# First gate product: x loaded first, half of each weight tile multiplied unsplit, constants loaded last

**Trace summary.** One profiled execution on the slowest core, in us unless ns is written; L12 is line 12 of the kernel. 1 busy time (PEld: TensorE's weight loads), 2 busy tenths in 40 slices (PEclk: granted clock), 3 DMA queues, 4 the chain that ended last, 5 costly groups with the idle time before them and its releaser, 6 DMA issues.

```text
span 2933.7 us, 59424 instructions
## 1 busy us (share of the span) xinstructions
PE 2843.5 (97%) x23588; PEld 2652.5 (90%) x23588; DVE 1998.5 (68%) x3146; ACT 1360.3 (46%) x1940; POOL 168.2 (6%) x290
## 2 busy tenths in 40 slices
PE   6899999999999999999999999999989999999998
PEld 5899989999988888889999999987989999998886
DVE  7987798777787777784447557664676666665555
ACT  4555444533455555554445444233454444444444
POOL 0022001111100000010000000120000000000000
PEclk9999999999999999999999999999999999999999
DMA  9997557887766666675555555300545555555553
GB/s 402 381 325 249 188 177 253 295 280 271 264 218 208 211 211 211 219 240 187 187 187 168 173 155 158 115 19 22 169 144 172 183 182 182 183 185 187 186 186 143
DMA packets 393112, 592.23 MB, mean 202 GB/s; under 512 B 20560, under 2 KB 350416, under 8 KB 372880
## 3 DMA queue, kind: packets, MB, share of 16 engines
q1 hardware_dynamic: 369712, 518.32, 52.9%
q0 software_dynamic: 20480, 67.13, 6.5%
q10 hardware_dynamic: 2784, 4.85, 0.5%
HBM read 586.05 MB, written 4.19 MB: 201 GB/s over the span
## 4 chain that ended last, share of the span: by engine, by line
PE 87%; DVE 8%; DMA 3%; ACT 2%; issue 0%; ACTq 0%; SPq 0%; DVEq 0%; POOL 0%; POOLq 0%
PE bank L474 19%; PE bank L475 18%; PE bank L476 18%; PE bank L481 16%; PE bank L482 8%; PE bank L1366 3%; DVE wlo L408 2%; DVE work L2319 2%; DMA ring<-w_in_dram 1%; DMA work<-w_ada_turned_dram 1%; ACT whi L397 1%; DMA res<-xT_dram 0%; DVE mats L3021 0%; PE bank L825 0%; DVE hx L2796 0%
## 5 line engine op out<-in xcount | busy, mean ns | idle before, releaser
L408 DVE TENSOR_TENSOR wlo<-ring,whi 128x1024 fp32r<-128x1024 f32 x908 | 1087.1, 1221 | 466.6 <-ACT whi L397 465.4
L397 ACT ACTIVATE whi<-ring 128x1024 fp32r<-128x1024 f32 x908 | 938.8, 1052 | 768.3 <-PE bank L476 493.5
L474 PE MATMUL bank<-hx,whi 128*128 128x256 f32 (+4 forms) x2720 | 781.8, 287 | 34.9 <-DVE hx L2343 23.2
L476 PE MATMUL bank<-hx,wlo 128*128 128x256 f32 (+4 forms) x2720 | 772.9, 284 | 0.0
L475 PE MATMUL bank<-hx,whi 128*128 128x256 f32 (+4 forms) x2720 | 772.8, 284 | 0.0
L481 PE MATMUL bank<-hx,whi 128*128 128x512 f32 x2112 | 741.8, 395 | 1.7 <-DVE res L788 0.8
L482 PE MATMUL bank<-hx,wlo 128*128 128x256 f32 x2112 | 591.6, 280 | 0.0
L474 PEld LDWEIGHTS bank<-hx,whi 128*128 128x128 f32 (+1 forms) x2720 | 514.8, 189 | 49.7 <-DVE wlo L408 26.9
L475 PEld LDWEIGHTS bank<-hx,whi 128*128 128x128 f32 (+1 forms) x2720 | 514.2, 189 | 1.1
L476 PEld LDWEIGHTS bank<-hx,wlo 128*128 128x128 f32 (+1 forms) x2720 | 512.8, 189 | 0.4
L481 PEld LDWEIGHTS bank<-hx,whi 128*128 128x128 f32 x2112 | 396.6, 188 | 96.8 <-DVE wlo L408 1.8
(11 more groups left out here) (380 smaller groups left out, 3153.6 us busy)
## 6 DMA issues: line engine op xcount, KB each, us to landing
ring<-w_in_dram SPq DMA_DIRECT2D x136, 1024.0 KB, 5.6
ring<-w_up_dram SPq DMA_DIRECT2D x88, 1024.0 KB, 5.1
ring<-w_down_dram SPq DMA_DIRECT2D x88, 1024.0 KB, 4.8
ring<-w_gate_up_dram SPq DMA_DIRECT2D x88, 1024.0 KB, 5.0
late_ring<-w_ada_turned_dram POOLq DMA_DIRECT2D x224, 256.0 KB, 4.9
work<-w_ada_turned_dram SPq DMA_DIRECT2D x32, 1024.0 KB, 10.6
ring<-w_oab_dram SPq DMA_DIRECT2D x32, 1024.0 KB, 6.9
ring<-w_out_dram SPq DMA_DIRECT2D x16, 1024.0 KB, 5.2
```

What stands on the lines that cost most here:

```text
L397: nc.scalar.activation(half_of(whi, u, h, n), ring[:, u % PLAN[phase][3], h * n // 2:(h + 1) * n // 2], ACT.Copy)\
L408: nc.vector.tensor_tensor(half_of(wlo, u, h, n), ring[:, u % PLAN[phase][3], h * n // 2:(h + 1) * n // 2], half_of(whi, u, h, n).bitcast(F ...
L474: nc.tensor.matmul(out_ap, a[0], b[0], start=start, stop=False, **kw)
L476: return nc.tensor.matmul(out_ap, a[1], b[0], start=False, stop=stop, **kw)
```

**Old kernel.**

| what | value |
|---|---|
| median of 3 runs | 2937.54 us |
| the profiled execution | 2935.46 us |
| its span, first to last instruction | 2933.7 us |
| mean granted TensorE clock | 0.995 of full speed |
| busy: PE, DVE, ACT | 2843.5, 1998.5, 1360.3 us |
| first `scale_tile`, last `scale_tile` | 31.46 us, 137.96 us |
| first matmul of the next phase | 149.34 us |

**Reference program.**

```python
c_act = jax.nn.silu(c)
mod = c_act @ w_ada[layer] + b_ada[layer]           # 6 vectors of 2048
sh1, sc1, gt1, sh2, sc2, gt2 = jnp.split(mod[:, None, :], N_MOD, axis=-1)
h = rmsnorm(x, g_mix[layer]) * (1 + sc1) + sh1
x = x + (1 + gt1) * mixer(h, ...)                    # first product: h @ w_in
# in mixer:
merged = jax.nn.sigmoid(g_a) * y_a + jax.nn.sigmoid(g_b) * y_b   # g_a: 2048 columns of h @ w_in
```

**Modification.**

- SP loads x first, then c. On ACT, eight of the sixteen squares come before Silu of c and eight after it.
- Of each weight tile of "ga", the first 1024 columns are no longer split. PE multiplies them as they lie in the ring by `h_raw`, an unrounded copy of h that ACT now writes to a place of its own in `work`: 8 matmuls of plain operands where 24 stood. The second half is split and multiplied as before. ACT and DVE do one half per tile, and count 2 for it.
- A ring slot comes free when PE has used it (`used`), no longer when DVE has made the rest (`lo_done`).
- DVE's list is written anew: per tile `scale_tile`, `hlo`, one weight rest, two sums. ACT's: hhi, raw copy, one rounding, then the modulation of the next tile.
- The constants are loaded behind the last tile.

```diff
--- before.py
+++ after.py
@@ -395,7 +395,7 @@
             if unit0[phase] or u >= 2 or not isinstance(i, int) or i:
                 nc.scalar.wait_ge(used, twice(phase, u, i) + (h - 3))
             nc.scalar.activation(half_of(whi, u, h, n), ring[:, u % PLAN[phase][3], h * n // 2:(h + 1) * n // 2], ACT.Copy)\
-                .then_inc(hi_done, 1)
+                .then_inc(hi_done, 2 if phase == "ga" else 1)
 
         def round_unit(phase, u, i, n=SLOT):
 
@@ -406,7 +406,7 @@
 
             nc.vector.wait_ge(hi_done, twice(phase, u, i) + (h + 1))
             nc.vector.tensor_tensor(half_of(wlo, u, h, n), ring[:, u % PLAN[phase][3], h * n // 2:(h + 1) * n // 2],
-                                    half_of(whi, u, h, n).bitcast(F32), ALU.subtract).then_inc(lo_done, 1)
+                                    half_of(whi, u, h, n).bitcast(F32), ALU.subtract).then_inc(lo_done, 2 if phase == "ga" else 1)
 
         def rest_unit(phase, u, i, n=SLOT):
 
@@ -510,6 +510,7 @@
         c_chunk = [work[:, WORK - 2 * LATE:WORK - LATE], work[:, WORK - LATE:WORK]]
         c_late = c_chunk + [consts[:, cw["past"][0]:cw["past"][0] + LATE], work[:, WORK - 3 * LATE:WORK - 2 * LATE]]
         yb_at = KW * T
+        h_raw = work[:, 6 * KW * T:8 * KW * T].rearrange("p (k t) -> p k t", k=KD)
         gate_a = work[:, 0:KD * T].rearrange("p (a t) -> p a t", a=KD)
 
         def ada_tile(u):
@@ -645,30 +646,28 @@
 
                 f = u % 2 * KD + u // 2
                 return feature_major(A["w_ada_turned"])[:, f:f + 1, :]
-            sp.dma_start(c_all, A["c_rows"]).then_inc(c_landed, 16)
-
             def load_ada(u):
 
                 if u >= ADA_SLOTS:
                     sp.wait_ge(ada_used, u - ADA_SLOTS + 1)
                 sp.dma_start(ada_tile(u).unsqueeze(1), ada_row(u)).then_inc(ada_landed[u % ADA_SLOTS], 16)
+            sp.dma_start(res[:, :, META:NT], A["xT"]).then_inc(x_loaded, 16)
+            sp.dma_start(c_all, A["c_rows"]).then_inc(c_landed, 16)
             load_ada(0)
             load_ada(1)
-            sp.dma_start(res[:, :, META:NT], A["xT"]).then_inc(x_loaded, 16)
             sp.dma_start(params[:], A["params"]).then_inc(params_in, 16)
             for k in range(KD):
                 if k >= NSLOT:
-                    sp.wait_ge(lo_done, twice("ga", k - NSLOT, 0) + 2)
+                    sp.wait_ge(used, twice("ga", k - NSLOT, 0) + 2)
                 sp.dma_start(weights(k % NSLOT, 1, D), feature_major(A["w_in"])[:, k:k + 1, GATE_OFF:GATE_OFF + D])\
                     .then_inc(landed[k % NSLOT], 16)
                 for u in (2 * k + 2, 2 * k + 3):
                     if u < 2 * KD:
                         load_ada(u)
-                if k == 4:
-                    sp.dma_start(consts[:], A["consts"]).then_inc(consts_in, 16)
+            sp.dma_start(consts[:], A["consts"]).then_inc(consts_in, 16)
             sp.wait_ge(ada_used, 2 * KD)
             sp.dma_start(posi, A["pos"]).then_inc(consts_in, 16)
-            free = [(lo_done, twice("ga", KD - NSLOT + s, 0) + 2) for s in range(NSLOT)]
+            free = [(used, twice("ga", KD - NSLOT + s, 0) + 2) for s in range(NSLOT)]
 
             def phase(name, units):
 
@@ -925,14 +924,18 @@
 
             handed_on[0] += 1
             for k in range(KD):
-                for h in range(2):
-                    is_split(pe, "ga", k, h, 0)
-                    if h == 0:
-                        tile_handed(k)
-                    for m in range(h * KW, (h + 1) * KW):
-                        last = threefold(bank[:, m // 2, (m % 2) * T:(m % 2 + 1) * T], [x[:, k % 2, m * P:(m + 1) * P] for x in (whi, wlo)],
-                                         [x[:, k, :] for x in h1], k == 0 and m % 2 == 0, False)
-                    last.then_inc(used, 1)
+                arrived(pe, "ga", k, 0)
+                pe.wait_ge(h_hi, k + 1)
+                for m in range(KW):
+                    last = nc.tensor.matmul(bank[:, m // 2, (m % 2) * T:(m % 2 + 1) * T], ring[:, k % NSLOT, m * P:(m + 1) * P],
+                                            h_raw[:, k, :], start=k == 0 and m % 2 == 0, stop=False, skip_group_check=True)
+                last.then_inc(used, 1)
+                is_split(pe, "ga", k, 1, 0)
+                tile_handed(k)
+                for m in range(KW, KD):
+                    last = threefold(bank[:, m // 2, (m % 2) * T:(m % 2 + 1) * T], [x[:, k % 2, m * P:(m + 1) * P] for x in (whi, wlo)],
+                                     [x[:, k, :] for x in h1], k == 0 and m % 2 == 0, False)
+                last.then_inc(used, 1)
             pe.wait_ge(consts_in, 32)
             phase_end(pe, 1, meet=False)
             phase_end(pe, 2, meet=False)
@@ -1732,13 +1735,13 @@
         @block.scalar
         def _(act):
             step = Steps(act, act_step)
+            act.wait_ge(x_loaded, 16)
+            square_tiles(T, range(KW), lambda k: x1[:, k, :])
             act.wait_ge(c_landed, 16)
             nc.scalar.activation(c_all, c_all, ACT.Silu).then_inc(c_ready, 1)
             act.wait_ge(ones_set, 1)
-            act.wait_ge(x_loaded, 16)
             load_root_table()
-            square_tiles(T, range(KD), lambda k: x1[:, k, :])
-            round_unit("ga", 0, 0)
+            square_tiles(T, range(KW, KD), lambda k: x1[:, k, :])
             norm_root(act, T)
             act.wait_ge(params_in, 16)
             act.wait_ge(rms_ready, 1)
@@ -1751,8 +1754,6 @@
                                           bias=mod[:, 2, k:k + 1]))
             modulation(0)
             for k in range(KD):
-                if k:
-                    round_unit("ga", k, 0)
                 if k == 2:
                     act.wait_ge(c_ready, 1)
                     for n in range(2):
@@ -1760,7 +1761,9 @@
                 act.wait_ge(h_scaled, k + 1)
                 h_of = dict(scale=gain[:, 0, k:k + 1], bias=mod[:, 0, k:k + 1])
                 nc.scalar.activation(hhi[:, k, 0:T], hT[:, k, 0:T], ACT.Identity, **h_of)
-                nc.scalar.activation(hT[:, k, 0:T], hT[:, k, 0:T], ACT.Identity, **h_of).then_inc(h_hi, 1)
+                nc.scalar.activation(h_raw[:, k, :], hT[:, k, 0:T], ACT.Identity, **h_of).then_inc(h_hi, 1)
+                arrived(act, "ga", k, 0)
+                round_half("ga", k, 0, 1)
                 if k + 1 < KD:
                     modulation(k + 1)
             handed["act"] += 1
@@ -2326,22 +2329,17 @@
             ada_sum(1)
             dve.wait_ge(params_in, 16)
             nc.vector.scalar_tensor_tensor(mod[:, 2, :], param("b_ada", KD, 2 * KD), 1.0, param("g_mix"), ALU.add, ALU.mult)
+            norms["dve"] += 1
+            dve.wait_ge(rooted, norms["dve"])
+            nc.vector.reciprocal(rms[:, 0:T], rms[:, 0:T]).then_inc(rms_ready, 1)
+            dve.wait_ge(rms_ready, 1)
             for k in range(KD):
-                if k + 1 < KD:
+                scale_tile(k)
+                dve.wait_ge(h_hi, k + 1)
+                nc.vector.tensor_tensor(hlo[:, k, 0:T], h_raw[:, k, :], hhi[:, k, 0:T].bitcast(F32), ALU.subtract).then_inc(h_lo, 1)
+                rest_half("ga", k, 0, 1)
+                if k < KD - 1:
                     ada_sum(2 * k + 2)
-                if k:
-                    scale_tile(k)
-                rest_unit("ga", k, 0)
-                if k == 0:
-                    norms["dve"] += 1
-                    dve.wait_ge(rooted, norms["dve"])
-                    nc.vector.reciprocal(rms[:, 0:T], rms[:, 0:T]).then_inc(rms_ready, 1)
-                    ada_sum(3)
-                    dve.wait_ge(rms_ready, 1)
-                    scale_tile(0)
-                dve.wait_ge(h_hi, k + 1)
-                nc.vector.tensor_tensor(hlo[:, k, 0:T], hT[:, k, 0:T], hhi[:, k, 0:T].bitcast(F32), ALU.subtract).then_inc(h_lo, 1)
-                if 0 < k < KD - 1:
                     ada_sum(2 * k + 3)
             handed["dve"] += 1
             rest_unit("sb", 0, 0)
```

**Effect.** Slower: a run takes 0.52% more time than it did.

The changed kernel took 2955.6 us (median of 5 runs, 2952.75 to 2957.93) against 2939.19 for the kernel before, timed beside it (5 runs, 2936.5 to 2939.99): a ratio of 1.0052, 95% interval 1.0041 to 1.0063. It is slower by 16.4 us, 12.1 to 18.5 by the interval. The forecast was 2948.3, slower by 10.8. The profiled execution took 2952.75, the fastest of the five, with a span of 2951.1 us, 17.4 more than before.

A forecast was written before the change was run, and what follows sets the result against it. The gate stage was taken as bound by DVE and transfers, within 2% of each other. Head -9.2 and loop +20.0 gave +10.8 on the median of 2937.54, so 2948.3 us; range 2941 to 2956.

The forecast's parts named there:

- The mechanism: Gate stage: with the new order DVE waits for ACT before hlo and before the weight rest, 2.1 us a tile.
- A tile: Gate stage, scale_tile to the next scale_tile: 8.36 us instead of 7.36 to 7.49, bounds 8.15 to 8.6.
- The loop: scale_tile(0) to scale_tile(15): fifteen tiles of 8.36 plus 1.1, 126.5 us instead of 106.5, a loss of 20.0.
- The head: Kernel start to scale_tile(0): 22.3 us instead of 31.46, a gain of 9.2, bounds 21.5 to 25.8.
- The table loads: ACT's two table switches at the start: 1.28 us each without drain; the skill's price would add 2.8.
- The end of the stage: From scale_tile(15) to PE's start of the next phase: 11.4 us as before, gain 0.
- Nothing takes the delay in: Behind the gate stage: PE is full from 160 us, so the 10.8 us delay reaches the end whole.
- Rival A: Gate stage: DVE's waits vanish, transfers set the pace at 7.49 us a tile, total 2934.2; chance 0.12.
- Rival B: Gate stage: PE at 1.2 GHz becomes the bound, 12.6 us a tile, total 2966 to 3015; chance 0.06.
- the later freeing of the slots: Weight ring in the gate stage: slots freed by PE's use have four tiles of time, so cost nothing.
- The eight unsplit matmuls: PE, first half of each weight tile: 0.43 us each, 3.4 against 2.8 before; idle time hides the 0.6.
- Rival C: Phase after the gate stage: spare time swallows the 10.8 us, total 2938 if all of it; chance 0.05.

The follow-up runs named there:

- e5: Kernel before, with only hlo moved ahead of both weight rests in VectorE's list (tiles 1 to 15): 2957.08 us, ratio 1.0058 to the kernel before.
- e1: Changed kernel, with one of a tile's two sums set between scale_tile and hlo in VectorE's list: 2935.49 us, ratio 0.9984 to the kernel before.
- e2: Changed kernel, with the old order of loads and squares at the start: 2962.41 us, ratio 1.0075 to the kernel before.

**Why the prediction was right, and where its sizes were off.**

- **Right, and near the edge.** The time fell inside the stated range, 0.4 below its upper end of 2956. The mechanism was right; the loss by the medians was half as large again as forecast, and in the profiled pair part of what took it so high lies far behind the stage, where nothing was forecast. That the time still fell inside is in part luck.
- **The mechanism.** Two waits per tile were foretold, 1.5 and 0.6; the trace has 1.43 and 0.59, both for ScalarE. e5 makes the loss with them alone, e1 undoes it by covering them.
- **A tile: 8.36 forecast, 8.37 to 8.43 measured** in 13 of the 15. Tile 2 took 9.47, the forecast 1.1 for its two copies being 1.04. One tile took 8.87 (75.52 to 84.39): its rest waited 1.03, though `whi` was done at 78.30, and the chain puts 0.48 of it down to nothing that the profile shows; e2 has the same at the same tile (8.86). The loop came to 127.85 (forecast 126.5): +1.35.
- **The head: 22.3 forecast, 23.97 measured.** The mis-sized term is the landing of x: used at 10.26, not at 9.0. I took a start-up of 2.4 from c's load, whose rows are longer. The view of transfers over the first 11 us, first of before and then of after, shows the difference (GB/s in 40 slices of 0.275 us, then packets):

```profile
GB/s 0 0 0 0 0 0 89 328 119 0 149 417 477 417 387 238 447 417 447 447 447 417 417 357 387 477 447 417 477 417 447 447 328 387 447 477 328 298 372 398
DMA packets 735, 3.46 MB, mean 314 GB/s; under 512 B 48, under 2 KB 351, under 8 KB 351
```
```profile
GB/s 0 0 0 0 0 0 0 0 34 82 101 156 197 261 313 335 376 384 391 380 384 372 384 369 402 372 402 372 402 372 428 387 492 454 417 425 357 447 417 387
DMA packets 2181, 3.04 MB, mean 276 GB/s; under 512 B 18, under 2 KB 2066, under 8 KB 2066
```

  With x in front, the bytes begin two slices later and take eight slices to reach 376 GB/s; nearly all packets are under 2 KB. Before, a load in rows of 8 KB stood in front, and 417 was there in the sixth slice from the first bytes. Behind x everything moves on: Silu at 14.13 (forecast 12.8), the second squares at 17.47, the last sum done near 21.6 (19.9). From there to `scale_tile(0)` 2.3 were forecast and measured.
- **The table loads.** The activation behind each stands 1.29 and 1.30 after the load's start (12.84 to 14.13, 16.06 to 17.36): no drain besides, as I had taken it. The Trainium skill ("ScalarE: Activation LUTs", What ACT_TABLE_LOAD costs) asks 2.66 for each switch, 1.38 of it for a drain; this trace does not agree, 1.28 to 1.30 is all that ScalarE's list pays here.
- **The end of the stage.** Nothing was forecast behind `scale_tile(15)`, and that held: 11.38 before, 11.15 after. So +13.6 enters the next phase where +10.8 was forecast: 1.67 from the head, 1.35 from the loop, -0.2 here.
- **Behind the stage.** "Nothing takes the delay in" held too. Instead 3.7 came on top in the profiled pair. The medians differ by 16.4, and the interval (12.1 to 18.5) holds 13.6 as well as 17.3, so how much of the 3.7 the change owns is not settled.
- **Rival A** (the transfers set the pace, 2934.2) fell for this kernel and came true in e1: 7.46 a tile, 420 GB/s, 2935.49. The rule of the Trainium skill ("Perfetto Trace Analysis", Identifying the Most-Contended Engine) to relieve the fullest engine was right about VectorE's rank. The changed kernel relieved it and lost 0.5%, but it also moved `hlo`, and e5 shows that this move alone costs as much; so the loss does not speak against the rule. With the hand-over covered (e1) the kernel is 0.16% faster than before; how much of that the relief gives is not shown.
- **Rival B** (TensorE at the low clock) has its beginning in the trace and not its end. The unsplit half of a tile, first after a pause of 1.88, then in the next tile:

```profile
69.05 5.38 PE L930 MATMUL bank<-work,ring 128*128 128x256 f32 x16 [1.88 <-ACT work L1764]
...
77.48 3.69 PE L930 MATMUL bank<-work,ring 128*128 128x256 f32 x16 [0.16 <-ACT work L1764]
```

  The windows around it (busy PE, PEld, DVE, ACT, POOL, clock, DMA share, GB/s):

```profile
70.00:72.00 2.00, 2.00 (x6) 1.59 (x5) 2.00 (x2) 0.00 (x0) 0.00 (x0) 0.50 1.00 393
...
74.00:76.00 2.00, 2.00 (x18) 1.95 (x17) 1.94 (x3) 0.36 (x2) 0.00 (x0) 1.00 0.96 279
```

  From 70 to 72 the granted clock is 0.50 (1.2 GHz). TensorE falls behind, is at full clock again from 74, and comes to the next tile with a pause of 0.16. That is the argument given against B. Neither VectorE nor ScalarE shows a wait for `used` in the loop, and SP one of 0.5 for a slot: the later freeing of the slots cost nothing, as forecast. The eight unsplit matmuls, forecast at 3.4 from 0.43 each, took 3.69 at full clock, which TensorE's idle time hid.
- **Rival C** (the next phase swallows it) fell: of 13.63 at the start of the next phase, 13.3 are there at 543.

**What to carry to other kernels.**

Work on a full engine may be the cover under which another engine answers it. Before such work is moved or taken away, walk the new list from each request to its use and count what stands between. Here the new list saved 1.1 us of VectorE's work a tile and bared 2.0 us of waiting, because it put the use directly behind the request; in e5 that order alone cost as much, with no work saved. The cure adds no work: keep an independent piece between request and use. And where a busy stage is freed of one bound, see which comes next: with the cover, transfers within 2% of VectorE's old pace took nearly all of the gain.

**What the runs showed of the hardware.**

- A first load of 2 MB in rows of 1 KB was used 9.37 us after its issue; the first load in 8 KB rows had 417 GB/s within 1.4 us of its first bytes, x only 376 after 2.2 us. That the length of the rows does it was not tested apart.
- Eight matmuls of two unsplit operands at 256 columns took 3.69 at full clock (0.46 each), and 5.38 where the clock was low for part of the time.
